# Loads of a modulation matrix issued from ScalarE's queue in place of SyncE's, beside a feed-forward block

## The chip, the cores and the metric

The kernel runs on one core of a Trainium2 chip. The metric is the device time of one execution in microseconds. Before the change it is 2767.88 us, the median of three runs (2767.67 to 2769.12). In the profile TensorE is PE, with its weight loads as PEld, VectorE is DVE, ScalarE is ACT, GpSimd is POOL and SyncE is SP. SP's own work is to issue DMAs and to wait.

## The reference

The program is two transformer blocks in float32 with sequence 1024 and width 1024. The part that this case is about lies in the first block's feed-forward (MLP) and in a small product that belongs to the second block but is computed beside it:

```python
# first block, last two lines: D_FF = 4096
h = rmsnorm(x, g_mlp[l])
hid = jnp.square(jax.nn.relu(jnp.einsum("bsd,df->bsf", h, w_mlp_in[l])))
x = x + jnp.einsum("bsf,fd->bsd", hid, w_mlp_out[l])
...
# second block: one vector through a 1024 x 6144 matrix
mod = jax.nn.silu(c) @ w_ada[l] + b_ada[l]
sh1, sc1, gt1, sh2, sc2, gt2 = jnp.split(mod, 6, axis=-1)
```

The second block has a feed-forward of the same size (`w_ff1`, `w_ff2`), which runs through the same code, without the modulation product beside it.

## The kernel before, in words

Every float32 product is made of three matmuls on rounded halves: ACT rounds an operand to its high part (`_hi`), DVE subtracts that from the operand for the low part (`_lo`), and PE multiplies high with high, low with high and high with low.

The feed-forward `ff(k)` (k is 0 for the first block, 1 for the second) computes its first matrix product in 16 units u of 256 columns each. A unit takes 7 products p of 12 matmuls each, after Strassen's scheme, so that `SEQ` is a list of 112 steps (p, u). All engines walk this list in step, each in its own program order. In the steps from u = 1 on the order is 2, 6, 5, 7, then 1 of the next unit, then 4 and 3. In each step m = (p, u):

- PE waits for the low part of the weights, `wq_lo`, for copies that free or save its PSUM bank, runs 12 matmuls (L2510 to L2512) and raises `made`.
- ACT waits for `made`. After products 1, 6 and 7 it copies the bank away (`part_kept`, L1174), since the next product of the chain adds to the same bank: 6 may start only when the copy after 1 is made, 7 only when the copy after 6 is, 4 only when the copy after 7 is. Only one product stands between 6 and 7 (it is 5), and between 7 and 4 (it is 1 of the next unit). After product 4 ACT applies relu and square (L1184, L1186) to the bank. Then, in every step, it rounds the same product's weights of the next unit, `unit_hi` (L1108), and after 6, 1 and 2 it squares another tile (L1190, L1192).
- DVE adds a PSUM bank to a copy after 2, 7 and 3 (`hidden_added`, L1812), subtracts for the low part of those weights, `unit_lo` (L1771), and then, in the first feed-forward alone, takes its part of the modulation product, `modulation(r)` (L1822 for the first of eight rows, L1824 for the rest).
- POOL makes the sums and differences of weights and of hidden tiles that the scheme wants.
- SP stores hidden tiles (`hidden_out`, L500) and loads the raw weights of a later unit (`unit`, L517, 1 MB).

The modulation product has 96 pieces r, each a 128x512 tile of `w_ada` (256 KB). Two buffers, `adab[0]` and `adab[1]`, hold them; `modulation(r)` multiplies piece r by a column of the vector and adds it to `adac`. The table `ADA_OPS` spreads the 96 pieces over the steps m = 8 to 103: over every eight steps, by m mod 8, it takes 0, 1, 1, 1, 2, 1, 1, 1 pieces. After eight pieces PE folds the sum down with four small matmuls (`modulation(n)`, L2477), behind step 17 + 8n, and waits there for `ada_s` to say that piece 8n + 7 is in; DVE's place for that piece is step 15 + 8n.

The loads of these pieces are the subject. In the kernel before, SP issues them: `ada_load(q)` (L513) waits until piece q - 2 has been used, by the semaphore `ada_s` that DVE raises, and issues the load into the buffer that this freed. SP walks the same list of steps, so that in step m it issues the loads r + 2 for the pieces r of that step, then its stores and unit loads.

Of the kernel before, what the change touches and what calls it, by code (L numbers as in the profile page):

```python
# [7 lines left out]
def build(nc, a, out):  # L8
# [7 lines left out]
    P = 128  # L16
# [31 lines left out]
    with ctx:  # L48
# [118 lines left out]
        adab = [at(f"ada{i}", [P, 512], f32, ROW0 + 2048 * i) for i in range(2)]  # L167
# [97 lines left out]
        ada_in, ada_s, ada_mm, ada_e, ada_ok = [sem("ada_in0"), sem("ada_in1")], sem("ada_sum"), sem("ada_mm"), sem("ada_e"), sem("ada_ok")  # L265
# [60 lines left out]
        NU = 16  # L326
        SEQ = [(1, 0)]
# [5 lines left out]
        NP = len(SEQ)  # L333
# [18 lines left out]
        ADA_OPS = {}  # L352
# [51 lines left out]
        def _(sp):  # L404
# [98 lines left out]
            def ff_loads(k, raw_after, x0, win, wout):  # L503

                units = win.rearrange("(k p) (u f) -> u p k f", p=P, f=256)
                rows = wout.rearrange("(v e g p) n -> v g p e n", e=2, g=2, p=P)

                def ada_load(q):

                    if q >= 2:  # L510
                        sp.wait_ge(ada_s, q - 1)
                    n, kk = q // 8, q % 8
                    sp.dma_start(adab[q % 2][:, :], a["w_ada_2"][0][kk * P:(kk + 1) * P, n * 512:(n + 1) * 512])\  # L513
                        .then_inc(ada_in[q % 2], 16)

                def unit(u):
                    sp.dma_start(ru[u % 2][:, :, :], units[u]).then_inc(u_in[u % 2].sem, 16)  # L517

                sp.wait_ge(w_lo, 8 * raw_after)
                unit(0)  # L520
                for t in range(NT):
                    sp.wait_ge(x_add, x0 + t + 1)
                    sp.dma_start(xr_d[k][:, t, :], xs[:, t, :]).then_inc(xr_out.sem, 16)
                sp.wait_ge(h_lo.sem, h_lo.base + 18 * k + 12)
                sp.wait_ge(ht_p.sem, ht_p.base + 4 * k + 4)
                unit(1)
                sp.wait_ge(wq_lo.sem, wq_lo.base + NP * k + WAT[3, 0])
                unit(2)
                if k == 0:
                    ada_load(0)  # L530
                    ada_load(1)
                for m, (p, u) in enumerate(SEQ):
                    if k == 0:
                        for r in ADA_OPS.get(m, ()):
                            if r + 2 < 96:
                                ada_load(r + 2)
                    if p == 7 and u:
                        hidden_out(k, u - 1, True)
                    if p == 3 and u + 1 < NU:
                        hidden_out(k, u, False)  # L540
                        if u + 3 < NU:
                            sp.wait_ge(wq_lo.sem, wq_lo.base + NP * k + WAT[3, u + 1])
                            unit(u + 3)

                def a_load(s):

                    p, v = STEPS[s]
                    if s == 0:
                        sp.wait_ge(wq_lo.sem, wq_lo.base + NP * (k + 1))
                    for q in range(2):  # L550
                        sp.wait_ge(ho_c[q].sem, ho_c[q].base + 16 * (8 * k + v + 1))
                        sp.wait_ge(ho_s[q].sem, ho_s[q].base + 16 * (8 * k + v + 1))
                    if s >= 4:
                        sp.wait_ge(a_lo.sem, a_lo.base + NS * k + raw_before(s) + 1)
                    sp.dma_start(a_raw[raw_slot(s)][:, :, :], hid_d[k][A_TILE[p], v]).then_inc(a_in[s % 4].sem, 16)

                def b_load(s):

                    p, v = STEPS[s]
                    if p == 3:  # L560
                        return
                    if s in (0, 4):
                        sp.wait_ge(made.sem, made.base + NP * k + AT[1 if s == 0 else 2, NU - 1])
                    if s == 8:
                        sp.wait_ge(c_add.sem, c_add.base + 48 * (k + 1))
                    if s in (10, 24):
                        sp.wait_ge(made.sem, made.base + NP * (k + 1))
                    if s >= 4:
                        sp.wait_ge(b_lo.sem, b_lo.base + NS * k + raw_before(s) + 1)
                    o = chain_b[:, 2 * v:2 * v + 2, :] if p == 1 else \  # L570
                        kept_b[v // 4][:, 2 * (v % 4):2 * (v % 4) + 2, :] if p == 6 else b_raw[raw_slot(s)][:, :, :]
                    n = 512 if p in (5, 6, 7) else 0
                    g = 1 if p in (2, 6, 4) else 0
                    sp.dma_start(o, rows[v, g][:, :, n:n + 512]).then_inc(b_in[s % 4].sem, 16)

                for s in range(NS):
                    if s == 6:
                        hidden_out(k, NU - 1, False)
                        hidden_out(k, NU - 1, True)
                    a_load(s)  # L580
                    b_load(s)
                    if 3 <= s < 11:
                        if s == 3:
                            sp.wait_ge(made.sem, made.base + NP * (k + 1))
                        elif s == 7:
                            sp.wait_ge(ho_c[1].sem, ho_c[1].base + 16 * 8 * (k + 1))
                            sp.wait_ge(ho_s[1].sem, ho_s[1].base + 16 * 8 * (k + 1))
                        sp.dma_start(xs[:, s - 3, :], xr_d[k][:, s - 3, :]).then_inc(xr_in.sem, 16)
# [302 lines left out]
        def _(act):  # L891
# [237 lines left out]
            def stats(j, h, junk, ready):  # L1129
# [3 lines left out]
                    row_sum(j, t, junk)  # L1133
                roots(j, h)

            def ff_setup(k):

                def full(n):
                    i, kk = n % 8, n % 4
                    act.wait_ge(f_tr.sem, f_tr.base + 16 * k + n + 1)  # L1140
                    o, x = ft[2 * (n // 8) + i // 4][:, kk, :], XB[n % 4][:, :]
                    if k:
                        l = A_(o, x, ACT.Identity, scale=amod[:, 8 + i:9 + i], bias=modc[:, 24 + i:25 + i])
                    else:
                        l = A_(o, x, ACT.Copy, scale=cols[:, c_gmlp + i:c_gmlp + i + 1])
                    l.then_inc(h_f.sem, 1)

                for n in range(8):
                    full(n)
                    act.wait_ge(h_f.sem, h_f.base + 16 * k + n + 1)  # L1150
                    A_(hq[1 + n // 4][0][:, n % 4, :], ft[n // 4][:, n % 4, :], ACT.Copy).then_inc(h_hi.sem, 1)
                for n in range(8, 16):
                    full(n)
                part_kept(k, 0, 0)
                for p, i in ((5, 0), (6, 0), (7, 2), (4, 1), (3, 3)):
                    for r in range(2):
                        if p in (5, 6):
                            act.wait_ge(ht_d.sem, ht_d.base + 4 * k + 2 * (p - 5) + r + 1)
                        elif p != 3:
                            act.wait_ge(ht_p.sem, ht_p.base + 4 * k + (0 if p == 7 else 2) + r + 1)  # L1160
                        if p == 4 and r == 0:
                            act.wait_ge(xr_out.sem, xr_out.base + 128 * (k + 1))
                        j = slice(2 * r, 2 * r + 2)
                        A_(hq[p][0][:, j, :], ft[i][:, j, :], ACT.Copy).then_inc(h_hi.sem, 1)
# [28 lines left out]

            def ff(k):

                ff_setup(k)
                for m, (p, u) in enumerate(SEQ):
                    if p == 1 and u:
                        part_kept(k, u, 0)
                    elif p == 6:  # L1200
                        part_kept(k, u, 1)
                    elif p == 7:
                        part_kept(k, u, 2)
                    elif p == 4:
                        if u in (0, NU - 1):
                            squared(k, u, T_A22)
                        squared(k, u, T_A12)
                    if u + 1 < NU:
                        for p_ in unit_split_at(p, u):
                            unit_hi(k, p_, u + 1)  # L1210
                    if p == 6:
                        squared(k, u, T_A11)
                    elif p == 1 and u >= 2:
                        squared(k, u - 1, T_A22)
                    elif p == 2 and u:
                        squared(k, u - 1, T_A21)
                    if u == NU - 1 and p in (7, 4):
                        step_hi(k, 0 if p == 7 else 1)
# [1499 lines left out]
```

## Time and profile before

| what | value |
|---|---|
| median of three runs | 2767.88 us |
| profiled execution's own time | 2767.88 us |
| its span | 2766.1 us |
| PE busy | 2509.3 us, 91% of the span |
| DVE busy | 1592.0 us, 58% |
| ACT busy | 1215.0 us, 44% |
| POOL busy | 862.1 us, 31% |

The span runs from the first to the last instruction of the program. The steps m = 8 to 103 of the first feed-forward lie at 968 to 1260 us of it, the same steps of the second at about 2145 to 2430 us. A busy share is an average over stages with different limits, so the rows below are cut to these two stretches. The start of a row is in microseconds from the span's start, the next number is its duration, and a bracket at the end tells how long the engine had been idle and what released it. Rows that follow each other on a line may overlap by some 0.1 us, since an engine starts the next instruction before the last has left it.

### The profile page before, as it was taken

Reading aid. Unit: us, or ns where it says so; the run is one execution under the profiler, and the core shown is the slowest. Engines: PE = TensorE matmul, PEld = TensorE weight load, DVE = VectorE, ACT = ScalarE, POOL = GpSimd, SP = SyncE. Lnnn points to the kernel's source line nnn. Section 1 sums busy time; section 2 is a strip of 40 time slices with the busy share of each in tenths; the row PEclk is TensorE's granted clock in tenths of the full one; section 3 lists DMA queues with packets and bytes.
Section 4 is the critical chain, followed back from the end, with each engine's and each line's share of the span. In section 5 each row is a group of like instructions: output and inputs, shape, how many; then the busy total and the mean of one; then the engine's idle time right before and its main releaser. Section 6 shows DMA issues by size and latency. Waiting matters only on the chain.

```text
span 2766.1 us, 32782 instructions
## 1 busy us (share of the span) xinstructions
PE 2509.3 (91%) x11852; PEld 2037.6 (74%) x11852; DVE 1592.0 (58%) x2780; ACT 1215.0 (44%) x2236; POOL 862.1 (31%) x756
## 2 busy tenths in 40 slices
PE   4997899997879799999999989987598999999997
PEld 3765778885668677777888867876486888877885
DVE  5357459875463687875545843335747444355675
ACT  6146357736212545444434443225415555543343
POOL 0222422221140255653243300004102656514142
PEclk9999999998999999999999989999898999999998
DMA  4102123334152267768755422222232444395344
GB/s 153 44 20 75 43 69 96 96 102 149 51 178 96 75 197 231 220 212 260 279 166 163 134 95 74 79 77 79 85 134 70 151 161 148 129 345 181 131 155 143
DMA packets 190128, 369.77 MB, mean 134 GB/s; under 512 B 13692, under 2 KB 58372, under 8 KB 189716
## 3 DMA queue, kind: packets, MB, share of 16 engines
q1 hardware_dynamic: 177620, 340.46, 37.5%
q10 hardware_dynamic: 8064, 14.68, 1.4%
q0 software_dynamic: 4288, 12.60, 1.4%
q8 instruction: 91, 1.49, 0.2%
q14 instruction: 65, 0.53, 0.1%
HBM read 266.95 MB, written 100.74 MB: 133 GB/s over the span
## 4 chain that ended last, share of the span: by engine, by line
PE 73%; DVE 12%; DMA 5%; ACT 5%; issue 4%; POOL 2%; SPq 0%; DVEq 0%; ACTq 0%; POOLq 0%
PE bank L2167 9%; PE bank L2168 9%; PE bank L2169 9%; PE bank L2536 7%; PE bank L2538 7%; PE bank L2537 7%; PE bank L2510 5%; PE bank L2512 5%; PE bank L2511 5%; DMA ada<-in_w_ada 3%; DVE ada_sum L1824 2%; PE bank L2344 1%; PE bank L2345 1%; PE bank L2346 1%; DVE w_lo L1414 1%
## 5 line engine op out<-in xcount | busy, mean ns | idle before, releaser
L2510 PE MATMUL bank<-hq_hi,wq_hi 128*128 128x512 f32 x896 | 354.8, 396 | 17.3 <-DVE hq_lo L1832 11.2
L2536 PE MATMUL bank<-ring_b_hi,ring_a_hi 128*128 128x512 f32 x896 | 351.3, 392 | 13.8 <-DVE xs L1877 8.4
L2512 PE MATMUL bank<-hq_hi,wq_lo 128*128 128x512 f32 x896 | 352.6, 394 | 0.0
L2511 PE MATMUL bank<-hq_lo,wq_hi 128*128 128x512 f32 x896 | 351.9, 393 | 0.0
L2537 PE MATMUL bank<-ring_b_lo,ring_a_hi 128*128 128x512 f32 x896 | 350.3, 391 | 0.0
L2538 PE MATMUL bank<-ring_b_hi,ring_a_lo 128*128 128x512 f32 x896 | 350.1, 391 | 0.0
L1919 DVE TENSOR_TENSOR ring_a_lo<-a_raw,ring_a_hi 128x1024 fp32r<-128x1024 f32 x112 | 146.3, 1306 | 233.4 <-ACT ring_a_hi L1242 233.2
L1242 ACT ACTIVATE ring_a_hi<-a_raw 128x1024 fp32r<-128x1024 f32 x112 | 118.7, 1060 | 341.2 <-PE bank L2538 320.7
L2510 PEld LDWEIGHTS bank<-hq_hi,wq_hi 128*128 128x128 f32 x896 | 170.4, 190 | 57.7 <-DVE hq_lo L1832 15.9
L1771 DVE TENSOR_TENSOR wq_lo<-unit_raw,wq_hi 128x512 fp32r<-128x512 f32 x160 | 159.2, 1001 | 87.3 <-ACT wq_hi L1108 85.2
L2536 PEld LDWEIGHTS bank<-ring_b_hi,ring_a_hi 128*128 128x128 f32 x896 | 169.0, 189 | 53.3 <-DVE xs L1877 7.4
L2512 PEld LDWEIGHTS bank<-hq_hi,wq_lo 128*128 128x128 f32 x896 | 170.1, 190 | 36.2
L2511 PEld LDWEIGHTS bank<-hq_lo,wq_hi 128*128 128x128 f32 x896 | 170.4, 190 | 35.2
L2538 PEld LDWEIGHTS bank<-ring_b_hi,ring_a_lo 128*128 128x128 f32 x896 | 169.2, 189 | 35.4
L2537 PEld LDWEIGHTS bank<-ring_b_lo,ring_a_hi 128*128 128x128 f32 x896 | 169.0, 189 | 34.9
L1108 ACT ACTIVATE wq_hi<-unit_raw 128x512 fp32r<-128x512 f32 x160 | 99.6, 626 | 168.7 <-PE bank L2512 101.3
L818 POOL TENSOR_TENSOR chain_b<-b_raw,chain_b 128x1024 f32<-128x1024 f32 x32 | 93.0, 2906 | 211.7 <-DMA b_raw<-in_w_ff 112.7
L1414 DVE TENSOR_TENSOR w_lo<-w_raw,w_hi 128x512 fp32r<-128x512 f32 (+3 forms) x128 | 86.6, 711 | 122.4 <-ACT w_hi L901 121.6
L901 ACT ACTIVATE w_hi<-w_raw 128x512 fp32r<-128x512 f32 (+3 forms) x184 | 105.8, 604 | 94.1 <-DMA w_raw<-in_w_in 30.2
L719 POOL TENSOR_TENSOR w_lo<-w_raw,w_hi 128x512 fp32r<-128x512 f32 x56 | 74.8, 1346 | 227.5 <-ACT w_hi L901 223.2
L1174 ACT ACTIVATE part<-bank 128x512 f32<-128x512 f32 x90 | 53.8, 598 | 155.0 <-PE bank L2512 155.0
L2167 PE MATMUL bank<-h_hi,w_hi 128*128 128x512 f32 (+1 forms) x288 | 112.3, 390 | 7.2 <-DVE w_lo L1414 7.2
(452 smaller groups left out, 5810.8 us busy)
## 6 DMA issues: line engine op xcount, KB each, us to landing
a_raw<-hidden_scratch SPq DMA_DIRECT2D x112, 512.0 KB, 3.3
hidden_scratch<-hidden SPq DMA_DIRECT2D x32, 1024.0 KB, 5.1
w_raw<-in_w_in SPq DMA_DIRECT2D x104, 256.0 KB, 2.9
ada<-in_w_ada SPq DMA_DIRECT2D x96, 256.0 KB, 3.0
hidden_scratch<-hidden SPq DMA_DIRECT2D x32, 768.0 KB, 4.7
unit_raw<-in_w_mlp_in SPq DMA_DIRECT2D x16, 1024.0 KB, 8.3
b_raw<-in_w_mlp_out SPq DMA_DIRECT2D x32, 512.0 KB, 4.6
unit_raw<-in_w_ff SPq DMA_DIRECT2D x16, 1024.0 KB, 5.3
```

Of the source, the lines that this page charges most:

```text
L1242: A_(ra_hi[s % 3][:, :, :], a_raw[raw_slot(s)][:, :, :], ACT.Copy).then_inc(a_hi.sem, 1)
L1771: tt(wq[p][1][:, :, :], unit_operand(p, u), wq[p][0][:, :, :].bitcast(f32), ALU.subtract).then_inc(wq_lo.sem, 1)
L1919: tt(ra_lo[r][:, :, :], a_raw[raw_slot(s)][:, :, :], ra_hi[r][:, :, :].bitcast(f32), ALU.subtract)\
L2167: mm(out, lh, rh, start=(i == 0), stop=False)
L2168: mm(out, lh, rl, start=False, stop=False)
L2169: last = mm(out, ll, rh, start=False, stop=(i == n - 1))
L2510: mm(o, lh[:, q, :], rh[:, q, :], start=(fresh and q == 0), stop=False, skip_group_check=True)
L2511: mm(o, lh[:, q, :], rl[:, q, :], start=False, stop=False, skip_group_check=True)
L2512: l = mm(o, ll[:, q, :], rh[:, q, :], start=False, stop=(q == 3), skip_group_check=True)
L2536: mm(o, ra_hi[r][:, e, js], rb_hi[r][:, e, :], start=(fresh and v == 0 and e == 0), stop=False, skip_group_check=True)
L2537: mm(o, ra_hi[r][:, e, js], rb_lo[r][:, e, :], start=False, stop=False, skip_group_check=True)
L2538: l = mm(o, ra_lo[r][:, e, js], rb_hi[r][:, e, :], start=False, stop=end, skip_group_check=True)
```

## The change

`ada_load` moves from SP's program to ACT's. ACT issues pieces 0 and 1 ahead of `ff_setup(0)`. In its loop, at the top of each step m, it takes the pieces r of the step before, m - 1, waits until DVE has used r, issues load r + 2, and only then goes on to its own work of step m. SP's loop is rewritten over units, and issues the stores and unit loads in the same order as before, without the 96 loads between them. The second feed-forward executes the same instructions on every engine as before.

```diff
--- before.py
+++ after.py
@@ -505,14 +505,6 @@
                 units = win.rearrange("(k p) (u f) -> u p k f", p=P, f=256)
                 rows = wout.rearrange("(v e g p) n -> v g p e n", e=2, g=2, p=P)
 
-                def ada_load(q):
-
-                    if q >= 2:
-                        sp.wait_ge(ada_s, q - 1)
-                    n, kk = q // 8, q % 8
-                    sp.dma_start(adab[q % 2][:, :], a["w_ada_2"][0][kk * P:(kk + 1) * P, n * 512:(n + 1) * 512])\
-                        .then_inc(ada_in[q % 2], 16)
-
                 def unit(u):
                     sp.dma_start(ru[u % 2][:, :, :], units[u]).then_inc(u_in[u % 2].sem, 16)
 
@@ -524,23 +516,14 @@
                 sp.wait_ge(h_lo.sem, h_lo.base + 18 * k + 12)
                 sp.wait_ge(ht_p.sem, ht_p.base + 4 * k + 4)
                 unit(1)
-                sp.wait_ge(wq_lo.sem, wq_lo.base + NP * k + WAT[3, 0])
-                unit(2)
-                if k == 0:
-                    ada_load(0)
-                    ada_load(1)
-                for m, (p, u) in enumerate(SEQ):
-                    if k == 0:
-                        for r in ADA_OPS.get(m, ()):
-                            if r + 2 < 96:
-                                ada_load(r + 2)
-                    if p == 7 and u:
+                for u in range(NU):
+                    if u:
+                        hidden_out(k, u - 1, False)
+                    if u + 2 < NU:
+                        sp.wait_ge(wq_lo.sem, wq_lo.base + NP * k + WAT[3, u])
+                        unit(u + 2)
+                    if u:
                         hidden_out(k, u - 1, True)
-                    if p == 3 and u + 1 < NU:
-                        hidden_out(k, u, False)
-                        if u + 3 < NU:
-                            sp.wait_ge(wq_lo.sem, wq_lo.base + NP * k + WAT[3, u + 1])
-                            unit(u + 3)
 
                 def a_load(s):
 
@@ -1133,6 +1116,14 @@
                     row_sum(j, t, junk)
                 roots(j, h)
 
+            def ada_load(q):
+
+                if q >= 2:
+                    act.wait_ge(ada_s, q - 1)
+                n, kk = q // 8, q % 8
+                act.dma_start(adab[q % 2][:, :], a["w_ada_2"][0][kk * P:(kk + 1) * P, n * 512:(n + 1) * 512])\
+                    .then_inc(ada_in[q % 2], 16)
+
             def ff_setup(k):
 
                 def full(n):
@@ -1193,8 +1184,15 @@
 
             def ff(k):
 
+                if k == 0:
+                    ada_load(0)
+                    ada_load(1)
                 ff_setup(k)
                 for m, (p, u) in enumerate(SEQ):
+                    if k == 0:
+                        for r in ADA_OPS.get(m - 1, ()):
+                            if r + 2 < 96:
+                                ada_load(r + 2)
                     if p == 1 and u:
                         part_kept(k, u, 0)
                     elif p == 6:
```

SP, at the end of one unit and through the next. In these rows `hidden_scratch<-hidden` is a store of hidden tiles, `unit_raw` a unit load and `ada` a piece of `w_ada`; the semaphores stand by an older name, `at_ol` for the squares done, `rope_ab` for POOL's sums, `at_mx` for `wq_lo`, `ada_sum` for pieces used. Before:

```order
L500 DMA hidden_scratch0<-hidden1_216 128x4x512 [waits rope_ab]
L513 DMA ada1_159<-in_w_ada_2 128x512 [waits ada_sum]
L513 DMA ada0_158<-in_w_ada_2 128x512 [waits ada_sum]
L513 DMA ada1_159<-in_w_ada_2 128x512 [waits ada_sum]
L513 DMA ada0_158<-in_w_ada_2 128x512 [waits ada_sum]
L500 DMA hidden_scratch0<-hidden0_215 128x3x512 [waits at_ol]
L517 DMA unit_raw0_195<-in_w_mlp_in 128x8x256 [waits at_mx]
L513 DMA ada1_159<-in_w_ada_2 128x512 [waits ada_sum]
```

and in the changed kernel:

```order
L500 DMA hidden_scratch0<-hidden1_216 128x4x512 [waits rope_ab]
L500 DMA hidden_scratch0<-hidden0_215 128x3x512 [waits at_ol]
L509 DMA unit_raw0_195<-in_w_mlp_in 128x8x256 [waits at_mx]
L500 DMA hidden_scratch0<-hidden0_215 128x4x512 [waits rope_ab]
L500 DMA hidden_scratch0<-hidden1_216 128x3x512 [waits at_ol]
```

The stores and unit loads stand in the same order with the same waits; the loads of `ada` between them are gone.

ACT in the three steps of products 1, 4 and 3, early in the loop: copy, round and square a tile (product 1 of the next unit), relu and square from the bank and round (product 4), round (product 3). `at_ex` is `made`, `at_pv` is DVE's sums done, `at_sc` POOL's sums of weights. Before:

```order
L1174 ACTIVATE part0_217<-bank1 128x512 [waits at_pv,at_ex]
L1108 ACTIVATE wq1_hi_179<-unit_raw0_195 128x512 [waits at_ex,xs_in0]
L1190 ACTIVATE hidden1_216<-hidden1_216 128x512 [waits at_pv]
L1192 ACTIVATE hidden1_216<-hidden1_216 128x512 [waits dsa_pv]
L1184 ACTIVATE hidden1_216<-bank0 128x512 [waits rope_ab,gate_out1,at_ex]
L1186 ACTIVATE hidden1_216<-hidden1_216 128x512 [waits at_oh]
L1108 ACTIVATE wq4_hi_185<-unit_raw1_196 128x512 [waits at_ex,xs_in1]
L1108 ACTIVATE wq3_hi_183<-unit_raw1_196 128x512 [waits at_ex,at_sc]
```

and in the changed kernel:

```order
L1124 DMA ada1_159<-in_w_ada_2 128x512 [waits ada_sum]
L1165 ACTIVATE part0_217<-bank1 128x512 [waits at_pv,at_ex]
L1091 ACTIVATE wq1_hi_179<-unit_raw0_195 128x512 [waits at_ex,xs_in0]
L1181 ACTIVATE hidden1_216<-hidden1_216 128x512 [waits at_pv]
L1183 ACTIVATE hidden1_216<-hidden1_216 128x512 [waits dsa_pv]
L1124 DMA ada0_158<-in_w_ada_2 128x512 [waits ada_sum]
L1175 ACTIVATE hidden1_216<-bank0 128x512 [waits rope_ab,gate_out1,at_ex]
L1177 ACTIVATE hidden1_216<-hidden1_216 128x512 [waits at_oh]
L1091 ACTIVATE wq4_hi_185<-unit_raw1_196 128x512 [waits at_ex,xs_in1]
L1124 DMA ada1_159<-in_w_ada_2 128x512 [waits ada_sum]
L1124 DMA ada0_158<-in_w_ada_2 128x512 [waits ada_sum]
L1091 ACTIVATE wq3_hi_183<-unit_raw1_196 128x512 [waits at_ex,at_sc]
```

A load with a wait for `ada_sum` now stands ahead of each step's first instruction, two of them ahead of one step in eight (and none ahead of another).

## Rows read from the trace of the kernel before

**Rows 1.** The two feed-forward loops compared; columns as in the header row.

```profile
core 0: us, PE busy (x) PEld busy (x) DVE busy (x) ACT busy (x) POOL busy (x), PEclk, DMA share, GB/s
968.00:1263.00 295.00, 281.09 (x1256) 229.94 (x1255) 234.04 (x235) 144.97 (x250) 169.59 (x111) 0.99 0.69 214
2145.00:2430.00 285.00, 283.77 (x1252) 234.34 (x1251) 119.05 (x146) 154.72 (x265) 161.42 (x115) 1.00 0.44 153
```

**Rows 2.** Who waited for whom, 968 to 1263 us: total, times, longest.

```profile
DVE ada_sum L1824 <- DMA ada<-in_w_ada: 31.5, 19, 4.6
DVE wq_lo L1771 <- ACT wq_hi L1108: 22.9, 15, 3.5
PE bank L2477 <- DVE ada_sum L1824: 13.7, 10, 2.4
```

**Rows 3.** PE in order of time: start, duration; products 8, 9 and 104.

```profile
968.26 0.39 PE L2510 MATMUL bank<-hq_hi,wq_hi 128*128 128x512 f32 x1
970.98 0.39 PE L2510 MATMUL bank<-hq_hi,wq_hi 128*128 128x512 f32 x1
...
1260.05 0.39 PE L2510 MATMUL bank<-hq_hi,wq_hi 128*128 128x512 f32 x1
```

**Rows 4.** DVE in order of time at 1068 and 1079 us.

```profile
1067.67 0.69 DVE L1771 TENSOR_TENSOR wq_lo<-unit_raw,wq_hi 128x512 fp32r<-128x512 f32 x1
1068.28 0.75 DVE L1824 SCALAR_TENSOR_TENSOR ada_sum<-ada,cact,ada_sum 128x512 f32<-128x512 f32 x1
1069.06 0.69 DVE L1812 TENSOR_TENSOR hidden<-bank,part 128x512 f32<-128x512 f32 x1
...
1079.23 0.75 DVE L1824 SCALAR_TENSOR_TENSOR ada_sum<-ada,cact,ada_sum 128x512 f32<-128x512 f32 x1
```

**Rows 5.** ACT in order of time at 1065, 1071 and 1099 us.

```profile
1065.20 0.60 ACT L1174 ACTIVATE part<-bank 128x512 f32<-128x512 f32 x1 [2.03 <-PE bank L2512]
1065.70 0.62 ACT L1108 ACTIVATE wq_hi<-wsum 128x512 fp32r<-128x512 f32 x1
...
1070.99 0.58 ACT L1184 ACTIVATE hidden<-bank 128x512 f32<-128x512 f32 x1
1072.14 0.61 ACT L1108 ACTIVATE wq_hi<-unit_raw 128x512 fp32r<-128x512 f32 x1
...
1099.90 0.63 ACT L1108 ACTIVATE wq_hi<-unit_raw 128x512 fp32r<-128x512 f32 x1 [4.90 <-PE bank L2512]
```

**Rows 6.** The loads of w_ada now: durations of the issue, then time to landing.

```profile
L513 SPq DMA_DIRECT2D ada<-in_w_ada x96: 327/328/1422, 953.2 to 1260.3; - x96
DMA to landing us min/median/max: 2.5/3.0/8.2
```

**Rows 7.** SP in order of time, 1077 to 1081 us.

```profile
1078.84 0.49 SPq L517 DMA_DIRECT2D unit_raw<-in_w_mlp_in  x1
1080.01 0.72 SPq L513 DMA_DIRECT2D ada<-in_w_ada  x1
```

**Rows 8.** ACT's DMA issues elsewhere in the kernel, 562 us.

```profile
562.06 0.33 ACTq L1019 DMA_DIRECT2D gates_scratch<-gstage  x1
562.43 0.63 ACT L901 ACTIVATE w_hi<-w_raw 128x512 fp32r<-128x512 f32 x1 [0.40 <-ACT gstage L1017]
```

**Rows 9.** DVE by line and shape, 970 to 1262 us: busy, mean ns, idle before.

```profile
L1824 DVE SCALAR_TENSOR_TENSOR ada_sum<-ada,cact,ada_sum 128x512 f32<-128x512 f32 x83 | 91.2, 1099 | 31.9 <-DMA ada<-in_w_ada 31.5
L1771 DVE TENSOR_TENSOR wq_lo<-unit_raw,wq_hi 128x512 fp32r<-128x512 f32 x69 | 76.1, 1105 | 14.4 <-ACT wq_hi L1108 13.5
L1822 DVE TENSOR_SCALAR ada_sum<-ada,cact 128x512 f32<-128x512 f32 x12 | 15.3, 1276 | 0.9 <-DMA ada<-in_w_ada 0.8
```

**Rows 10.** DVE around the same split, 1100 us.

```profile
1100.57 0.69 DVE L1771 TENSOR_TENSOR wq_lo<-unit_raw,wq_hi 128x512 fp32r<-128x512 f32 x1
```

**Rows 11.** DVE when that load had landed.

```profile
1088.30 0.75 DVE L1824 SCALAR_TENSOR_TENSOR ada_sum<-ada,cact,ada_sum 128x512 f32<-128x512 f32 x1 [3.29 <-DMA ada<-in_w_ada]
```

**Rows 12.** DVE in the second loop, 2145 to 2430 us, by line and shape.

```profile
L1771 DVE TENSOR_TENSOR wq_lo<-unit_raw,wq_hi 128x512 fp32r<-128x512 f32 x71 | 60.7, 856 | 70.5 <-ACT wq_hi L1108 69.6
```

## The prediction

> **What bounds the kernel now.** I read the busy time by stage first. In the first feed-forward's loop PE is busy 281 of 295 us and DVE 234; in the second, which has no modulation beside it, PE 284 of 285 and DVE 119 [rows 1]. So the modulation product brings DVE to 79% and costs PE some time. The waits of that stretch say how [rows 2]: DVE waits 31.5 us for pieces of `w_ada` to land, and PE in turn waits 13.7 us for DVE's sum at L2477.
>
> The pace comes from the starts of products. One product takes 970.98 - 968.26 = 2.72 us. Product 8 starts at 968.26 and product 104 at 1260.05 [rows 3], so 96 steps take 291.8 us, 3.04 a step, where PE alone would need 96 x 2.72 = 261.1. PE is the bound with about 30 us of holes, of which the twelve groups of L2477 are the cause.
>
> The third view is the order of time on DVE and ACT. ACT is ahead: it follows `made` closely, and mostly waits for PE. DVE is behind: at 1065.20 ACT makes the copy for product 7 of unit 5 (step 39), while DVE uses the piece of step 38 only from 1068.28 to 1069.03 [rows 4, 5]. DVE can be late without harm, because `wq_lo` is made seven steps ahead of its use. ACT cannot: PE needs its copies after 6 and 7 one product later.
>
> **The change, part by part.** *Removed from SP.* 96 issues and their waits. SP was not the limit. A load now starts within 0.03 us of its buffer's release (DVE has used a piece at 1079.23 + 0.75 = 1079.98 and SP issues at 1080.01; the loads' median issue of 328 ns is far under a step) [rows 4, 6, 7], and stores and unit loads keep their order. I cost this at nothing.
>
> *Two loads ahead of the setup.* 2 x 0.37 us on ACT (the next paragraph's price), in the stretch where ACT then waits for PE's transposes. Nothing, and 0.7 us if that cover is gone.
>
> *The issue itself.* ACT has issued DMAs elsewhere: the issue takes 0.33 us, and the next ACT instruction starts 562.43 - 562.06 = 0.37 us after it [rows 8]. There are 94 in the loop (96 [rows 6] less the first two). By ACT's busy time alone (145 of 295 us [rows 1]) that would be free.
>
> *The wait.* This is the part that I expect to decide. At the top of step m ACT waits until DVE has finished the pieces of step m - 1. Behind that wait stand ACT's copy and its rounding for step m. DVE's subtraction of step m waits for that rounding, and DVE's piece of step m stands behind the subtraction. So ACT and DVE, which overlap now, take turns: DVE piece, ACT issue, ACT copy, ACT rounding, DVE subtraction, DVE piece. In the example above ACT's copy at 1065.20 would have had to wait until 1069.03, 3.8 us, and product 4, which needs that copy, with it. The loop's length, term by term:
>
> - DVE's subtraction: mean 1105 ns [rows 9], less the 0.08 by which the next instruction starts before it ends (1067.67 to 1068.28 is 0.61 for a row of 0.69 [rows 4]): 1.03.
> - DVE's piece: 83 x 1099 and 12 x 1276 ns [rows 9], mean 1.12, and 0.03 to the next start (1068.28 + 0.75 to 1069.06 [rows 4]): 1.15.
> - From DVE's end to ACT's issue: 0.03, as for SP [rows 4, 7]. Issue: 0.37.
> - From the start of ACT's rounding to the start of DVE's subtraction: 1100.57 - 1099.90 = 0.67 [rows 5, 10].
> - In three of seven steps a copy stands ahead of the rounding, 1065.70 - 1065.20 = 0.50. In one of seven relu and square do, 1072.14 - 1070.99 = 1.15 [rows 5]. Mean over the steps (1.50 + 1.15) / 7 = 0.38.
>
> ACT's squares of the other tiles and DVE's L1812 run beside the other engine's part of the turn and are left out.
>
> Of eight steps seven carry the wait, since one has no piece behind it, while the pieces are eight. Eight steps: 8 x (1.03 + 1.15) + 7 x (0.03 + 0.37 + 0.67) + 8 x 0.38 = 17.4 + 7.5 + 3.0 = 27.9 us, 3.49 a step. That is over PE's 2.72 and over today's 3.04, so this loop becomes the bound, and PE's holes at L2477 are no longer added to it. 96 x 3.49 = 335, which is 43 over 291.8.
>
> Three corrections. (a) DVE's instructions are long where POOL works beside them: the subtraction takes 0.69 us at its shortest here and 1.1 in the mean [rows 4, 9], and in the second loop, with DVE at 42%, its larger group has a mean of 856 ns [rows 1, 12]. In the changed loop DVE would stand at 234 / 335 = 70%. Going linearly from 0.79 and 1.105 to 0.42 and 0.88 (a little over that group's mean), 70% gives 1.05, so 0.05 less; the same for the piece; together 96 x 0.1 = -10. (b) The loop starts with DVE abreast of PE and ends with PE two products ahead: -5. (c) Pieces that land late. Some take up to 8.2 us from issue [rows 6], all the more beside a unit load: a piece issued at 1080.01, 1.2 us behind 1 MB on the same queue [rows 7], let DVE start only at 1088.30, after 3.29 us of idling [rows 11]. Each of the 19 waits shrinks by the two steps' added length, 2 x 0.45 = 0.9 us: from 31.5 to some 15, half of which I take because the pieces come on a queue of their own: +7. Sum: 43 - 10 - 5 + 7 = +35 us.
>
> Of queues the Trainium skill says, in "DMA: Bandwidth & Descriptors", section "Issuing engines are not separate DMA queues", that DMAs from any engine end on the same 16 DMA engines and interleave, and that another issuing engine saves only the time of the sequencer. The trace shows a sequencer on SP that had nothing to save. By that rule term (c) is the full 15 and the sum +43.
>
> The profiled execution took 2767.88 us, which is the median too, so nothing is added: **2767.9 + 35 = 2803 us**.
>
> Bounds. The most: no relief on DVE (a at 0), the late pieces at 15, so 43 - 5 + 15 = +53, 2821. The least that the mechanism allows: DVE's instructions as short as in the second loop (0.88 and, in proportion, 0.90 for the piece): 8 x (0.80 + 0.93) + 7.5 + 3.0 = 24.3 us per eight steps, 3.04 a step, nothing lost: 2768; with -5 at the ends, 2763.
>
> **Rivals.** *A: the pieces land sooner, and the wait costs nothing: faster.* The mechanism is the queue: a piece no longer lies behind a 1 MB unit load, DVE's 31.5 us of waiting go, DVE keeps within two steps of PE, and L2477 finds its sum ready. It decides where DVE is then so early that ACT's new wait ends ahead of `made`. The price: each of the twelve L2477 groups keeps about 0.8 us (four small matmuls and the restart), so 96 steps take 261.1 + 9.6 = 270.7, 21 us less: 2747. For it speaks [rows 7, 11]. Against it, that the wait is ended only when DVE has both subtracted and used its piece: after a product's end this takes 0.1 + 0.67 + 1.03 + 1.15 = 2.95 us at the mean durations, with a copy 3.45, and the next product ends after 2.72. So the turn is too long at the present means even with every piece there in time. The Trainium skill, same page, section "Queues, rings and completion order", says that a DMA engine goes round the queues that have work and changes at packets; a small load would then pass a large one. No row here shows a load of each queue side by side.
>
> *B: no change.* ACT's wait and PE's shorter holes at L2477 cancel. That needs 3.04 a step, the low bound above: 2763 to 2770. Against it stands that DVE would have to run as if POOL did not disturb it, while POOL's share is 57% in both loops.
>
> *C: worse than the sum.* PE now stops briefly in most steps, and the late pieces hold ACT too, so that a load's delay enters ACT, PE and DVE at once. With 31.5 us of landing waits kept in full: 43 - 5 + 31 = +69, 2837.
>
> **How the numbers follow.** Forecast (the turn-taking loop, some 2775 to 2822) 78%; C 6%; B 6%; A 10%. The likeliest gives 2803. The range is 2772 to 2824: it leaves out A, most of C and some of B. A measurement of this kernel tells 0.2%, 5.5 us, from no change. Faster by more: A, 10%. Within it: B with a little of the forecast's low end, 7%. Slower: 83%.
>
> **What would show it.** If I am right, the same 96 steps take about 327 us in the new profile. ACT's L1165 and L1091 (the copy and the rounding) are released by `ada_sum` on DVE in place of PE, DVE's subtraction waits for ACT in nearly every step (22.9 us in all now [rows 2]), PE's products stop for `part` copies, L2477 hardly waits, and the second loop is unchanged. ACT's issue takes 0.33 us. DVE's mean for the subtraction is near 1.05. Wrong would be: 96 steps in 292 us or less, ACT still released by PE, or DVE waits for landings that have gone while its turn with ACT does not show. A longer issue than 0.33 us on ACT would put the cost in another term.

## The result, and the profile after

The changed kernel takes 2815.02 us (median of four runs, 2811.94 to 2817.8) where the kernel before, run beside it, takes 2768.5. It is slower by 46.5 us. The ratio, which rests on more runs than these two medians and so is not quite their quotient, is 1.0163, with a 95% interval from 1.0147 to 1.0178. The forecast was 2803, slower by 35, with a range from 2772 to 2824.

Most of the difference lies in the 96 steps of the first feed-forward, where the profile of the changed kernel has these two product starts, of product 8 and of product 104 (PE in order of time; the start, the duration, and in the bracket the idle time before):

```profile
971.35 0.39 PE L2508 MATMUL bank<-hq_hi,wq_hi 128*128 128x512 f32 x1
...
1309.43 0.77 PE L2508 MATMUL bank<-hq_hi,wq_hi 128*128 128x512 f32 x1 [5.06 <-ACT part L1165]
```

1309.43 - 971.35 = 338.1 us against 291.8 [rows 3], 46.3 us more. In the second feed-forward the same 96 steps take 261.1 us in either profile. The rest of the changed execution's excess (its span is 2820.8 us against 2766.1, in a run of 2823.73 us that was the longest) lies before and behind the loop in shifts of 1 to 3 us. One of them belongs to the change: products 104 and 105, behind the stop of 5.06 us, take 2.2 us more than before. The runs below begin product 0 anywhere between 933.6 and 939.7 us, so the others are not read further.

By stretches of time the busy times are, with the columns of [rows 1]:

```profile
971.00:1315.00 344.00, 298.08 (x1258) 239.88 (x1257) 210.77 (x236) 144.04 (x250) 160.92 (x112) 0.94 0.57 186
2195.00:2480.00 285.00, 284.22 (x1254) 235.18 (x1253) 120.08 (x148) 154.79 (x267) 163.93 (x116) 1.00 0.43 150
```

DVE's share falls from 79% to 61%, ACT has hardly more work than before, and PE's granted clock has a mean of 0.94 in the first loop. No engine is full. That is how a chain of hand-overs looks: every engine waits for another. Who waits for whom says so (the first loop; total us, times, longest; the rows of POOL and of the weight loads are left out):

```profile
DVE wq_lo L1769 <- ACT wq_hi L1091: 97.9, 77, 2.4
ACT part L1165 <- DVE ada_sum L1822: 68.2, 28, 5.3
ACT wq_hi L1091 <- DVE ada_sum L1822: 59.1, 26, 4.3
PE bank L2508 <- ACT part L1165: 34.6, 11, 6.0
DVE ada_sum L1822 <- DMA ada<-in_w_ada: 15.2, 10, 3.0
ACT wq_hi L1091 <- PE bank L2510: 13.9, 7, 2.4
ACT part L1165 <- PE bank L2510: 10.8, 7, 2.8
PE bank L2475 <- DVE ada_sum L1822: 8.5, 6, 2.4
ACT hidden L1175 <- PE bank L2510: 5.6, 2, 3.1
```

The first three rows are a circle: DVE's subtraction waits for ACT's rounding (97.9 us; 22.9 before [rows 2]), and ACT's copies and roundings wait for DVE's piece (68.2 and 59.1). In the kernel before, the same copies and roundings had PE as their releaser:

```profile
ACT part L1174 <- PE bank L2512: 76.7, 40, 6.8
ACT wq_hi L1108 <- PE bank L2512: 50.8, 36, 4.9
```

PE now waits for ACT's copies (34.6 us), which before it hardly did. One turn of the circle in order of time, ACT first and then DVE:

```profile
1108.79 0.33 ACTq L1124 DMA_DIRECT2D ada<-in_w_ada  x1
1109.23 0.60 ACT L1165 ACTIVATE part<-bank 128x512 f32<-128x512 f32 x1 [1.93 <-DVE ada_sum L1822]
1109.72 0.62 ACT L1091 ACTIVATE wq_hi<-wsum 128x512 fp32r<-128x512 f32 x1
...
1108.02 0.75 DVE L1822 SCALAR_TENSOR_TENSOR ada_sum<-ada,cact,ada_sum 128x512 f32<-128x512 f32 x1
1110.01 0.69 DVE L1810 TENSOR_TENSOR hidden<-bank,part 128x512 f32<-128x512 f32 x1 [1.25 <-issue]
1110.62 0.69 DVE L1769 TENSOR_TENSOR wq_lo<-wsum,wq_hi 128x512 fp32r<-128x512 f32 x1
1111.26 0.75 DVE L1822 SCALAR_TENSOR_TENSOR ada_sum<-ada,cact,ada_sum 128x512 f32<-128x512 f32 x1
```

DVE starts a piece at 1108.02 and ends it at 1108.77. ACT issues its load at 1108.79, starts the copy at 1109.23 and the rounding at 1109.72. DVE adds at 1110.01, subtracts at 1110.62 and comes to its next piece at 1111.26: 3.24 us after the last, where PE needs 2.72 for a product. DVE's idle time of 1.25 us before 1110.01 is ACT's issue and copy. From the start of the issue to ACT's next instruction it is 0.44 us here, and 0.44 in the median over the steps too. From the start of the rounding to DVE's subtraction it is 0.90 here, since L1810 comes between.

### The profile page after: what moved, and what is told of

Same layout as the page of the kernel before. It is cut to its first block, busy times and chain, and to the rows that moved or that the text cites. A ratio compares the mean times of both kernels' runs of the same rounds, so it can differ in the third digit from the quotient of the medians.

```text
span 2820.8 us, 32782 instructions
## 1 busy us (share of the span) xinstructions
PE 2534.2 (90%) x11852; PEld 2055.3 (73%) x11852; DVE 1568.2 (56%) x2780; ACT 1213.6 (43%) x2236; POOL 850.9 (30%) x756
## 4 chain that ended last, share of the span: by engine, by line
PE 46%; DVE 5%; ACT 3%; DMA 2%; issue 1%; POOL 1%; ACTq 0%; SPq 0%; DVEq 0%; POOLq 0%
PE bank L2534 7%; PE bank L2535 7%; PE bank L2536 7%; PE bank L2508 4%; PE bank L2165 4%; PE bank L2509 4%; PE bank L2510 4%; PE bank L2166 4%; PE bank L2167 4%; DMA ada<-in_w_ada 1%; DVE ada_sum L1822 1%; DVE ring_a_lo L1917 0%; DMA w_raw<-in_w_out 0%; PE bank L2663 0%; DVE ring_b_lo L1920 0%
## 5 line engine op out<-in xcount | busy, mean ns | idle before, releaser
L2508 PE MATMUL bank<-hq_hi,wq_hi 128*128 128x512 f32 x896 | 362.2, 404 | 54.6 <-ACT part L1165 36.1
L1769 DVE TENSOR_TENSOR wq_lo<-unit_raw,wq_hi 128x512 fp32r<-128x512 f32 x160 | 147.0, 923 | 149.4 <-ACT wq_hi L1091 148.1
L754 POOL TENSOR_TENSOR hidden<-hidden 128x512 f32<-128x512 f32 x32 | 41.2, 1289 | 260.3 <-issue 201.6
```

Of the source, the lines that this page charges most:

```text
L1769: tt(wq[p][1][:, :, :], unit_operand(p, u), wq[p][0][:, :, :].bitcast(f32), ALU.subtract).then_inc(wq_lo.sem, 1)
L2508: mm(o, lh[:, q, :], rh[:, q, :], start=(fresh and q == 0), stop=False, skip_group_check=True)
```

## The experiments

Each run was timed beside the kernel before on the same chip, and the median of the kernel before differs a little from chip to chip (2768.5 to 2771.7), so the ratio is what is compared. The loop is again the time from product 8 to product 104, in one profiled execution of the run.

| run | median us | ratio (95%) | loop us |
|---|---|---|---|
| before | 2768.5 | | 291.8 |
| changed | 2815.0 | 1.0163 (1.0147 to 1.0178) | 338.1 |
| the wait alone | 2794.3 | 1.0078 (1.0057 to 1.0098) | 313.3 |
| one step later | 2781.9 | 1.0046 (1.0029 to 1.0063) | 302.5 |
| the issue alone | 2772.1 | 1.0001 (0.9988 to 1.0014) | 294.5 |
| before, no loads | 2751.4 | 0.9929 (0.9906 to 0.9952) | 272.4 |
| the wait, no loads | 2781.1 | 1.0031 (1.0020 to 1.0043) | 302.0 |
| three buffers, SP | 2754.7 | 0.9935 (0.9912 to 0.9959) | 273.8 |
| three buffers, ACT | 2752.6 | 0.9931 (0.9913 to 0.9948) | 273.4 |
| unit loads in parts | 2781.6 | 1.0046 (1.0026 to 1.0066) | 297.8 |
| fold later, changed | 2810.8 | 1.0138 (1.0121 to 1.0155) | 331.5 |
| fold later, before | 2769.4 | 0.9992 (0.9981 to 1.0002) | 291.5 |

### The wait alone

```diff
                 for m, (p, u) in enumerate(SEQ):        # ACT, kernel before
+                    if k == 0:
+                        for r in ADA_OPS.get(m - 1, ()):
+                            if r + 2 < 96:
+                                act.wait_ge(ada_s, r + 1)
```

> The kernel before, with the loads still issued by SP, and in ACT's program the wait of the changed kernel alone: at the top of step m ACT waits for the pieces of step m - 1, and issues nothing. Turn-taking (ACT and DVE alternate because of the wait): most of the cost is there; the loop of 96 steps, 292 us before and 338 us changed, takes 338 less the issues, 7 x 0.37 per eight steps = 31 us at most, so 307 to 320 us, and the kernel 2783 to 2797 us. If the issues on ACT are the cost: 2768, as before. If the queue or later landings are the cost: 2768, as before.

The kernel takes 2794.34 us, the loop 313.3, both within what turn-taking expected: 21.5 us over the loop before. The circle stands in the waits of this run, with the loads still on SP:

```profile
DVE wq_lo L1775 <- ACT wq_hi L1108: 72.7, 51, 3.2
ACT wq_hi L1108 <- DVE ada_sum L1828: 63.2, 28, 5.3
ACT part L1174 <- DVE ada_sum L1828: 48.1, 27, 5.3
```

So a wait that moves no work and no transfer costs as turn-taking says. Neither the issues on ACT nor its queue can explain this part.

### The issue alone

```diff
+    spare_d = nc.dram_tensor("spare_scratch", (P, 1024), f32).ap()
...
                 for m, (p, u) in enumerate(SEQ):        # ACT, kernel before
+                    if k == 0:
+                        for r in ADA_OPS.get(m - 1, ()):
+                            if r + 2 < 96:
+                                act.dma_start(spare_d[:, 8 * r:8 * r + 8], a["w_ada_2"][0][0:P, 8 * r:8 * r + 8])...
```

> The kernel before, and besides at the top of the same 94 places a small transfer (128 rows of 32 B, from the matrix to a scratch tensor that nobody reads) issued by ACT with no wait. Turn-taking: ACT has more time over than the 94 x 0.37 = 35 us, so at most a few us: 2768 to 2772. If the issues on ACT are the cost: 2768 + 31 to 35, about 2800.

The ratio is 1.0001; the one profiled loop is 2.7 us longer than before. Each of these issues even took more of ACT than the real ones (the form, then the shortest, median and longest duration in ns):

```profile
L1203 ACTq DMA_DIRECT2D spare_scratch<-in_w_ada x94: 497/498/1502, 975.6 to 1257.7; - x94
```

94 x 0.5 = 47 us of ACT's time cost nothing beyond the interval (some 4 us to either side), where ACT waits for PE. Put behind the wait, inside the circle, the real issues, with all that moving the loads brings, cost 338.1 - 313.3 = 24.8 us of loop. From the end of DVE's piece to ACT's next instruction it is 0.47 us in the median in the changed kernel and 0.03 with the wait alone, so by count it would be 84 x 0.44 = 37 us. An issue is free in one place and paid for the greater part in another; ACT's busy time tells nothing of which.

### One step later

```diff
-                        for r in ADA_OPS.get(m - 1, ()):
+                        for r in ADA_OPS.get(m - 2, ()):
```

> The changed kernel with each wait and load on ACT one step later: at the top of step m for the pieces of step m - 2. Same 96 issues from ACT, same queue. Turn-taking: ACT's copy and rounding of step m can now run while DVE uses the piece of step m - 1, so the alternation is broken; the loop returns to about 292 us and the kernel to 2760 to 2772 us. If the issues or the queue are the cost, the kernel stays near 2815. If late landings decide, it gets worse than 2815, since each load is issued later.

2781.91 us: 33 us of the 46 come back, but not all, and the expected 2760 to 2772 was missed. Its waits:

```profile
DVE ada_sum L1822 <- DMA ada<-in_w_ada: 37.2, 24, 4.7
DVE wq_lo L1769 <- ACT wq_hi L1091: 29.0, 21, 4.0
ACT part L1165 <- DVE ada_sum L1822: 28.3, 11, 4.0
PE bank L2475 <- DVE ada_sum L1822: 17.0, 11, 2.8
```

The circle is open: DVE waits 29.0 us for ACT's rounding, not 97.9. But a load is issued up to a step later, with the same two buffers, and now DVE waits 37.2 us for landings (31.5 before), and each such wait reaches ACT and PE. The two-piece lead is the limit here, as the run with three buffers on ACT shows, which is this one with a third buffer.

### Landings: no loads, without and with the wait

```diff
-                            if r + 2 < 96:
+                            if r + 2 < 2:
                                 ada_load(r + 2)
...
-                dve.wait_ge(ada_in[r % 2], 16 * (r // 2 + 1))
+                dve.wait_ge(ada_in[r % 2], 16)
```

> The kernel before with only pieces 0 and 1 of the matrix loaded; DVE uses them 48 times each and waits for no further landing, so the modulation is not the reference's. It bounds what sooner landings could give. If landings are what costs PE its holes at L2477: DVE's 31.5 us of waiting go, the loop takes 271 to 275 us, the kernel about 2747 to 2752. If DVE's own work with POOL beside it is what makes its sum late: 2760 to 2768.

Only pieces 0 and 1 are ever loaded, so in this run and the next the modulation is not the reference's. The kernel takes 2751.41 us, the loop 272.4. DVE's pieces and subtractions together are about as long as before (means of 1.18 and 1.06 us, where they were 1.12 and 1.11); only the landings have gone, and PE's wait at the fold with them: it was 13.7 us [rows 2], and is

```profile
PE bank L2477 <- DVE ada_sum L1824: 0.3, 1, 0.3
```

So 291.8 - 272.4 = 19.4 us of the kernel's 30 us of holes were late landings. The same with the wait on ACT:

> The wait of the changed kernel on ACT, nothing issued there, and only pieces 0 and 1 ever loaded (by SP), DVE using them again and again, so the modulation is not the reference's. Against the run with the wait alone (2794, loop 313 us) it takes away the landings. Turn-taking by itself, without late landings: eight steps at 1.9 a step for DVE, seven hand-overs of 0.70 and 3.0 for the copies are 23 to 25 us, 2.9 to 3.1 a step, so a loop of 280 to 298 us and a kernel of 2757 to 2778 us; hardly a product at half clock. If late landings are the main cost of the wait (a landing then stops ACT and PE too), the loop falls to about 273 us and the kernel to 2751, as in the run without loads or wait.

2781.06 us, loop 302.0, a little over the top of what was expected. Turn-taking alone costs 302.0 - 272.4 = 29.6 us. With landings on both sides it cost 21.5. A slower loop gives each load more time, and with the wait alone DVE's own waiting for landings was down from 31.5 to 17.4 us.

### Three buffers, on SP and on ACT

```diff
-        adab = [at(f"ada{i}", [P, 512], f32, ROW0 + 2048 * i) for i in range(2)]
+        adab = [at(f"ada{i}", [P, 512], f32, MISC + 1856 + 2048 * i) for i in range(3)]
...
-                    if q >= 2:
-                        sp.wait_ge(ada_s, q - 1)
+                    if q >= 3:
+                        sp.wait_ge(ada_s, q - 2)
...
-                                ada_load(r + 2)
+                                ada_load(r + 3)
```

`modc`, which is written only behind the loop, moves beside other tiles that hold nothing live then, and the third buffer overlaps them. On ACT the wait is besides at the top of step m for the pieces of step m - 2.

> The kernel before with three buffers for the pieces in place of two, the third in space that holds nothing live at that time; SP issues load r + 3 when piece r is used. If the lead of two pieces is too short for loads of up to 8 us: DVE's waiting for landings falls from 31.5 to under 6 us, PE's holes at L2477 to 0.7 each, the loop to 272 to 278 us and the kernel to 2750 to 2757. If the landings are late by lack of bandwidth rather than of lead, the loads pile up and it stays above 2762.

> The changed kernel (loads issued by ACT) with three buffers and the wait at the top of step m for the pieces of step m - 2, load r + 3. If only the tight wait is at fault and neither ACT's queue nor its issues: 2750 to 2762, like three buffers on SP or a little over. If issuing from ACT costs in itself (94 x 0.37 us = 35 us) it stays above 2780.

2754.69 and 2752.64 us, ratios 0.9935 and 0.9931: both beat both kernels, and the two do not differ beyond their intervals. The loads do not land sooner than before; DVE only needs them later (SP's first, then ACT's; what DVE waited for, and the time to landing):

```profile
  DMA ada<-in_w_ada: 3.9, 5
DMA to landing us min/median/max: 2.5/3.1/8.4
```

```profile
  DMA ada<-in_w_ada: 6.8, 7
DMA to landing us min/median/max: 2.5/3.4/7.2
```

ACT issues all 96 loads in the second of these, so what was at fault in the change is neither ACT's queue nor the issues as such. It is where the wait stands in ACT's program, with the issue behind it, and how near it is to the piece that it waits for: one step of distance gave back 338.1 - 302.5 = 35.6 us of loop, and the third buffer another 302.5 - 273.4 = 29.1. The near wait with three buffers was not run.

### Unit loads in parts

```diff
-                    sp.dma_start(ru[u % 2][:, :, :], units[u]).then_inc(u_in[u % 2].sem, 16)
+                    for i in parts:
+                        sp.dma_start(ru[u % 2][:, 2 * i:2 * i + 2, :], units[u][:, 2 * i:2 * i + 2, :])\
+                            .then_inc(u_in[u % 2].sem, 16)
...
+                    if p in (2, 6, 5) and 1 <= u and u + 2 < NU:
+                        unit(u + 2, ({2: 1, 6: 2, 5: 3}[p],))
```

> The kernel before, two buffers, with each 1 MB unit load as four loads of 256 KB, in both feed-forwards; in the loop the parts stand one step apart, between the loads of pieces. If pieces land late because they lie behind a unit load on the same queue, DVE's waiting falls from 31.5 to 10 to 20 us and the kernel to 2755 to 2764. If the stores of hidden tiles (0.75 and 1 MB) do it, or total traffic, it stays within 2766 to 2771.

Slower: 2781.61 us, outside both cases. By the ratio that is 13 us, of which the profile has 6.0 in the loop; the unit loads of the second feed-forward are in parts too, and the rest is not explained here. The pieces did land in better time, 2 of the 96 after more than 5 us in place of 16, but the units came too late for POOL and ACT:

```profile
POOL wsum L763 <- DMA unit_raw<-in_w_mlp_in: 63.5, 13, 6.7
ACT wq_hi L1112 <- DMA unit_raw<-in_w_mlp_in: 32.6, 9, 6.8
...
  DMA ada<-in_w_ada: 9.5, 13
...
DMA to landing us min/median/max: 2.5/2.9/6.5
```

DVE's waiting for pieces is 9.5 us over its whole use of the pieces, where it was 33.2 in the kernel before, so whole unit loads do stand in the pieces' way; but the last part of a unit, three steps behind the first, keeps POOL waiting 63.5 us and ACT 32.6, more than was won. I had taken the time until product 1 of the next unit as the limit, and not POOL's sums ahead of it.

### PE's fold three products later

A second sum tile, which DVE's groups of eight pieces fill in turn, and

```diff
-                    if k == 0 and m % 8 == 1 and m >= 17:
-                        modulation((m - 17) // 8)
+                    if k == 0 and m % 8 == 4 and m >= 20:
+                        modulation((m - 20) // 8)
```

> The changed kernel (two piece buffers, tight wait, issues on ACT) with a second sum tile, and PE's fold of eight pieces (L2477 before) three products later, behind step 20 + 8n. Its question is the 13 us of the changed loop (338 us) that DVE's, ACT's and the landings' terms (325) leave open. If PE's stop at the fold adds to the turn-taking, since PE then comes late and ACT waits for it: the loop falls to 322 to 330 us and the kernel to 2797 to 2808. If the fold's stop lies within ACT's own delay, or the open rest is something else: 336 to 340 us and 2812 to 2820.

> The kernel before with the same later fold and second sum tile, loads on SP, two buffers. DVE's landings stay late (some 31 us of waiting), but DVE may be late by three more products before PE stops. If the holes of PE come from the fold's wait alone: PE's wait there goes, the loop falls from 292 to 272 to 276 us, the kernel to 2749 to 2756, like three buffers. If a late DVE stops PE elsewhere (sums in PSUM, copies): 280 us or more, 2758 or more.

In the changed kernel the loop falls from 338.1 to 331.5, 6.6 us, and the time to 2810.8, between the two cases. The intervals of the two ratios overlap (1.0147 to 1.0178, 1.0121 to 1.0155), so this gain is hardly clear of the noise, and DVE's wait for ACT's rounding is as good as unchanged from its 97.9 us:

```profile
DVE wq_lo L1769 <- ACT wq_hi L1091: 97.1, 77, 2.4
```

What the fold's stop adds to the turn-taking is not shown by this; it is not the whole of the open rest. In the kernel before nothing is gained (0.9992), though PE no longer waits at the fold, because DVE's lateness finds another way to PE:

```profile
ACT hidden L1190 <- DVE hidden L1812: 33.2, 18, 4.9
PE bank L2512 <- DVE hidden L1812: 13.7, 8, 3.7
```

A hole in PE that one wait ends is not the price of that wait. The late landings had to go, not the place where they showed.

## Why the prediction came out as it did

**What bounds the kernel before: right, but for the cause of the holes.** The bound is PE, with 30 us of holes that come with the pieces. Of these 19 were late landings, as the run without loads (2751) and the three buffers (2755) show; the other 272.4 - 261.1 = 11.3 stay when no load is left, 0.9 us for each fold. The prediction gave the twelve groups of L2477 as the cause of all. Their wait can be taken away, and the loop stays at 291.5 (fold later, before): they are where the lateness showed.

**What was costed at nothing: right.** SP's part, the order of stores and units, and the issue by ACT's busy time (the run with the issue alone). The issue takes the 0.33 us that were expected, but its price within the turn was too low: ACT's next instruction starts 0.44 us after the issue in the median, not 0.37. The issues themselves, and the landings:

```profile
L1124 ACTq DMA_DIRECT2D ada<-in_w_ada x96: 334/334/450, 923.1 to 1308.3; - x96
DMA to landing us min/median/max: 2.5/3.0/5.6
```

**The turn-taking: right in mechanism.** The circle is in the trace, and the wait alone brings it about. What the prediction wanted to see was there, but for two points: PE still waited 8.5 us at the fold (13.7 before), where it should hardly wait, and DVE's subtractions took 0.93 to 0.95 us, not 1.05.

**The terms of the sum: four were mis-sized, in part against each other.** DVE's time line in the loop gives them. The groups of DVE in the changed kernel (busy us, mean ns, idle before and its releasers):

```profile
L1822 DVE SCALAR_TENSOR_TENSOR ada_sum<-ada,cact,ada_sum 128x512 f32<-128x512 f32 x84 | 85.8, 1021 | 15.6 <-DMA ada<-in_w_ada 15.2
L1769 DVE TENSOR_TENSOR wq_lo<-unit_raw,wq_hi 128x512 fp32r<-128x512 f32 x70 | 65.2, 933 | 73.2 <-ACT wq_hi L1091 73.2
L1810 DVE TENSOR_TENSOR hidden<-bank,part 128x512 f32<-128x512 f32 x41 | 28.3, 690 | 17.6 <-issue 8.8 <-ACT part L1165 3.7 <-PE bank L2510 2.8
L1769 DVE TENSOR_TENSOR wq_lo<-wsum,wq_hi 128x512 fp32r<-128x512 f32 x28 | 26.6, 952 | 24.7 <-ACT wq_hi L1091 24.7
```

- Correction (a), DVE's instructions get shorter: I took 0.05 us each, -10. Their means fell by more, from 1105 to 933 ns for the larger group of subtractions and from 1099 to 1021 for the pieces. Over the 98 subtractions and 96 pieces of this stretch that is about -25 us. DVE's share was taken at 70% and is 61%; on the prediction's own line that gives 1.00 us, so the line was too flat as well.
- The hand-overs: I took 7 x 1.07 + 3.0 = 10.5 us per eight steps, 126 in all, in which L1812 (now L1810), 28 us, was to be hidden, so that DVE would be idle for 98. It was idle for 97.9 us before subtractions and 17.6 before L1810, 115.5: 17 us more. Two terms of the hand-over were too small. The issue with the start of ACT's next instruction took 0.44 us, not 0.37, which is 6 us over 84 steps. From the start of ACT's rounding to DVE's subtraction it was 0.73 us in the mean over the steps with a wait, not 0.67, which is 5 us, most of it after product 7, where L1812, left out in the prediction as running beside, stands ahead of the subtraction. The remaining 6 us are not told apart. A late PE can hold them, against the sentence that with the circle as the bound PE's holes are no longer added: ACT's idle time that PE ended is 10.8 + 13.9 + 5.6 = 30.3 us (three rows of the waits above). Most of that runs beside DVE's own work, though. Only 8.7 us of DVE's idle time fall together with a wait of ACT's for PE, or are a wait for PE themselves, and this is the most that a late PE added to the circle.
- The clock has a part in PE's lateness, but a small one in the time. After the longest stop, of 5.98 us, PE goes on like this:

```profile
1250.72 0.76 PE L2508 MATMUL bank<-hq_hi,wq_hi 128*128 128x512 f32 x1 [5.98 <-ACT part L1165]
1251.29 0.63 PE L2509 MATMUL bank<-hq_lo,wq_hi 128*128 128x512 f32 x1
1251.71 0.63 PE L2510 MATMUL bank<-hq_hi,wq_lo 128*128 128x512 f32 x1
```

The second and third start 0.42 us apart in place of 0.23 (12 in 2.72 us [rows 3]). The granted clock of the stretch (columns as in [rows 1], the clock is the 0.50, third from the end) is

```profile
1250.72:1256.00 5.28, 5.28 (x13) 4.13 (x14) 3.60 (x3) 2.16 (x4) 2.95 (x2) 0.50 0.71 248
```

which is half, the lower of the clock's two levels, 1.2 GHz, after PE had stood still for 5.98 us. Eight of the 96 products took over 1 us longer than the usual 2.9 in the changed kernel, 14.9 us together; two did in the kernel before, 3.2 us, six with the wait alone, none with three buffers. Of the 16 times that ACT waited for PE only three, 8.1 us, stand directly behind a slow product, one of them behind product 104; behind the others it was not PE that held ACT.
- Correction (c), late pieces: +7 taken, 15.2 measured, the figure that I had before halving it. The halving rested on the pieces' own queue. That queue had some effect: the longest landing fell from 8.2 to 5.6 us, and beside a unit load a piece took 4.0 us in the mean where it had taken 4.6. But the median stayed at 3.0, and a longer lead took most of DVE's waiting away on either queue (3.9 and 6.8 us left). By the Trainium skill's rule ("DMA: Bandwidth & Descriptors", "Issuing engines are not separate DMA queues") the full 15 stood. The trace agrees, with 15.2 us, and so do the runs with three buffers, in which SP's and ACT's loads give the same time.
- Correction (b), -5 for the ends: nothing of it came. Product 104 itself stood in a stop of 5.06 us.

By these sizes 335 - 25 + 17 + 15 = 342 us, against 338.1 measured; the rest is overlap of neighbours on DVE. My sum had 327. That DVE's shorter work (15 more than taken) and the longer hand-overs (17 more) nearly cancel is luck; the landings (8) and the ends (5) make most of the 11 us between 327 and 338.

**The rivals.** A, faster by sooner landings: the gain exists (21 us forecast, 17 to 19 with three buffers), but two pieces of lead don't give it, on whichever queue. B fell. C named what happened in part, late pieces that stop ACT and PE at once and a slower PE, and priced it too high at 69.

## What to carry to other kernels

Before a wait goes into an engine's program, ask what stands behind it there, and whether the engine waited for depends on that same work. If so, two engines that overlapped take turns, and busy shares fall everywhere. The price is the sum around the circle less the pace of the present bound; an instruction within the circle is paid for the greater part (24.8 of 37 us here), and a like one outside it was free. Where a double-buffered load is late beside larger transfers, look for a third buffer before moving its issue: here 2 KB a partition were worth 0.7%, and with that slack it did not matter which engine issued.

## What the hardware showed that I had not expected

On SP's queue in the kernel before, a 256 KB load landed in 2.7 us in the mean where neither a unit load nor a store was in flight, in 4.6 us beside a 1 MB unit load, and once in 8.2 us. The longest was 8.4 us with three buffers on SP, and 5.6 to 7.2 us from ACT's queue. A DMA issue has no fixed price on ACT either: it took 334 ns for a 256 KB piece, but 497 ns for 4 KB from DRAM to DRAM. DVE's subtraction, of one shape, had a mean of 1105 ns in the loop before, 933 in the changed one and 856 in the second feed-forward [rows 12], where DVE has the most idle time; I had expected 50 ns of that first fall of 172.
